# Semaphores cleared inside the following stage, constants loaded inside the stages

## What was changed

Each stage now has two stacks: its semaphores are in `sems`, its memory in `ctx`. At a stage's end `retire` releases the semaphores of the stage before it and puts its own aside, uncleared. GpSimd clears these at the head of its program in the following stage. Stages in which GpSimd had no program get one that does only this. The last stage's semaphores are cleared at the end in a block of their own, as before. `const_tiles` only reserves memory and names the transfers; the stage issues them on SyncE, and one engine waits for them: the norm loads the identity matrix behind its first tile of x, the gates load seven tables of the recurrent part behind their own four inputs, the attention projection loads the rope table first, and the sample queries load attention's eight tables behind their own transfer.

```diff
+retired = []
+def clear_retired(pool):
+    for _, handles in retired:
+        for s in handles:
+            pool.sem_clear(s)
+def retire(stack, handles):
+    while retired:
+        retired.pop()[0].close()
+    retired.append((stack, handles))
...
 # in every stage
-        used = []
+        used, sems = [], ExitStack()
...
-            used.append(ctx.enter_context(nc.semaphore(f"{tag}_{name}")))
+            used.append(sems.enter_context(nc.semaphore(f"{tag}_{name}")))
...
-        ctx.callback(clear_semaphores, nc, used)
+        ctx.callback(retire, sems, used)
         block = ctx.enter_context(nc.Block())
+        @block.gpsimd
+        def _(pool):
+            clear_retired(pool)
...
 # norm_rows
                 if m == 1:
                     sp.dma_start(gn[:], gain).then_inc(gain_in, 16)
+                    for dst, src in consts:
+                        sp.dma_start(dst, src).then_inc(consts_in, 16)
...
         def _(pe):
+            pe.wait_ge(consts_in, 16 * len(consts))
...
 # gate_rows
                 sp.dma_start(dst, src).then_inc(loaded, 16)
+            for dst, src in consts:
+                sp.dma_start(dst, src).then_inc(consts_in, 16)
...
+            dve.wait_ge(consts_in, 16 * len(consts))
             starts = slice(TP, T, DT)
...
 # att_project
         def _(sp):
+            for dst, src in consts:
+                sp.dma_start(dst, src).then_inc(consts_in, 16)
             for n in range(len(items)):
                 put(sp, n)
...
             h_rest(0)
             rests(0)
+            dve.wait_ge(consts_in, 16 * len(consts))
...
 # sample_queries
             sp.dma_start(qi_odd[:], qi_t[64:P, :, TP:T]).then_inc(odd_in, 16)
+            for dst, src in consts:
+                sp.dma_start(dst, src).then_inc(consts_in, 16)
+            sp.wait_ge(consts_in, 16 * len(consts))
...
 # build
-        def load_consts(stack, tag, names):
+        def const_tiles(stack, names):
             tiles = {n: sb(stack, f"c_{n}", list(a[n].shape)) for n in names}
-            done = stack.enter_context(nc.semaphore(f"{tag}_consts"))
-            with nc.Block() as block:
-                @block.sync
-                def _(sp):
-                    for n in names:
-                        sp.dma_start(tiles[n][:], a[n]).then_inc(done, 16)
-                    sp.wait_ge(done, 16 * len(names))
-            clear_semaphores(nc, [done])
-            return tiles
+            return tiles, [(tiles[n][:], a[n]) for n in names]
...
+        for stack, handles in retired:
+            clear_semaphores(nc, handles)
+            stack.close()
+        retired.clear()
```

More of the change, by code:

```diff
@@ L68, in _, with norm_rows @@
                 pool.sem_clear(s)
+retired = []
[7 more added lines that the diff above has]
+    retired.append((stack, handles))
 TG = 3
-def norm_rows(nc, tag, const, x_in, gain, h_t):
+def norm_rows(nc, tag, const, consts, x_in, gain, h_t):
     ident = const["ident"]
@@ L95, in norm_rows @@
         gain_in = sem("gain_in")
+        consts_in = sem("consts_in")
         sq_done = sem("sq_done")
@@ L444, in level_width, with gate_rows @@
     return (NT - 1) * P if b >= 16 else (TP if b >= 4 else T)
-def gate_rows(nc, const, h_t, w_gates, b_gates, m0, lb_logits, rows, cols, lb, one_lb, m_out):
+def gate_rows(nc, const, consts, h_t, w_gates, b_gates, m0, lb_logits, rows, cols, lb, one_lb, m_out):
     ident = const["ident"]
@@ L453, in sb @@
             return ctx.enter_context(nc.sbuf_tensor(f"g_{name}", shape, dt))
-        used = []
+        used, sems = [], ExitStack()
         def sem(name):
-            used.append(ctx.enter_context(nc.semaphore(f"g_{name}")))
+            used.append(sems.enter_context(nc.semaphore(f"g_{name}")))
             return used[-1]
@@ L624, in psum @@
             return ctx.enter_context(nc.psum_tensor(f"r_{name}", shape, F32))
-        used = []
+        used, sems = [], ExitStack()
         def sem(name):
-            used.append(ctx.enter_context(nc.semaphore(f"r_{name}")))
+            used.append(sems.enter_context(nc.semaphore(f"r_{name}")))
             return used[-1]
@@ L1368, with att_project @@
 KL = LAST
-def att_project(nc, const, h_t, w_att, w_att_i, q_all, kc_t, v_c, kd_t, v_d, qi_t, ki_t, w_i, outs):
+def att_project(nc, const, consts, h_t, w_att, w_att_i, q_all, kc_t, v_c, kd_t, v_d, qi_t, ki_t, w_i, outs):
     ident = const["ident"]
@@ L1381, in sb @@
             return ctx.enter_context(nc.sbuf_tensor(f"p_{name}", shape, dt))
-        used = []
+        used, sems = [], ExitStack()
         def sem(name):
-            used.append(ctx.enter_context(nc.semaphore(f"p_{name}")))
+            used.append(sems.enter_context(nc.semaphore(f"p_{name}")))
             return used[-1]
@@ L1623, in sb @@
             return ctx.enter_context(nc.sbuf_tensor(f"a_{name}", shape, dt))
-        used = []
+        used, sems = [], ExitStack()
         def sem(name):
-            used.append(ctx.enter_context(nc.semaphore(f"a_{name}")))
+            used.append(sems.enter_context(nc.semaphore(f"a_{name}")))
             return used[-1]
@@ L2575, in _, with sample_queries @@
             dve.wait_ge(snormed, 1)
-def sample_queries(nc, new, q_all, kc_t, v_c, kd_t, v_d, qi_t, ki_t, w_i):
+def sample_queries(nc, consts, new, q_all, kc_t, v_c, kd_t, v_d, qi_t, ki_t, w_i):
     with ExitStack() as ctx:
         qi_odd = ctx.enter_context(nc.sbuf_tensor("q_qi_odd", [64, 2, TS], F32))
-        used = [ctx.enter_context(nc.semaphore(f"q_{n}")) for n in ("odd_in", "steps", "copied")]
-        odd_in, steps, copied = used
-        ctx.callback(clear_semaphores, nc, used)
+        sems = ExitStack()
+        used = [sems.enter_context(nc.semaphore(f"q_{n}")) for n in ("odd_in", "steps", "copied", "consts_in")]
+        odd_in, steps, copied, consts_in = used
+        ctx.callback(retire, sems, used)
         block = ctx.enter_context(nc.Block())
+        @block.gpsimd
+        def _(pool):
+            clear_retired(pool)
         @block.sync
@@ L2622, in _, with attention_mixer @@
             dve.wait_ge(steps, n + 2)
-def attention_mixer(nc, sb, load_consts, const, a, h_mem, h_t, q_all):
+def attention_mixer(nc, sb, const_tiles, const, a, h_mem, h_t, q_all):
     with ExitStack() as st:
@@ L2637, in attention_mixer @@
         with ExitStack() as rt:
-            rc = dict(const, **load_consts(rt, "rope", ["rope"]))
-            att_project(nc, rc, h_t, a["w_att"], a["w_att_i"], q_all, kc_t, v_c, kd_t, v_d, qi_t, ki_t, w_i,
+            tiles, consts = const_tiles(rt, ["rope"])
+            att_project(nc, dict(const, **tiles), consts, h_t, a["w_att"], a["w_att_i"], q_all, kc_t, v_c, kd_t, v_d, qi_t, ki_t, w_i,
                         (a["kc"], a["vc"], a["kd"], a["vd"], a["ki"]))
         h_mem.close()
-        sample_queries(nc, new, q_all, kc_t, v_c, kd_t, v_d, qi_t, ki_t, w_i)
         with ExitStack() as rt:
-            rc = dict(const, **load_consts(rt, "attend", ["neg_future", "sel", "sel_sum", "sel_tok", "hot", "negs", "first_half", "second_half"]))
-            attention(nc, rc, a, new, q_all, kc_t, v_c, kd_t, v_d, qi_t, ki_t, w_i, neg_lam)
+            tiles, consts = const_tiles(rt, ["neg_future", "sel", "sel_sum", "sel_tok", "hot", "negs", "first_half", "second_half"])
+            sample_queries(nc, consts, new, q_all, kc_t, v_c, kd_t, v_d, qi_t, ki_t, w_i)
+            attention(nc, dict(const, **tiles), a, new, q_all, kc_t, v_c, kd_t, v_d, qi_t, ki_t, w_i, neg_lam)
 def build(nc, a):
@@ L2653, in sb @@
             return stack.enter_context(nc.sbuf_tensor(name, shape, dtype, side=side))
-        def load_consts(stack, tag, names):
+        def const_tiles(stack, names):
             tiles = {n: sb(stack, f"c_{n}", list(a[n].shape)) for n in names}
-            done = stack.enter_context(nc.semaphore(f"{tag}_consts"))
-            with nc.Block() as block:
-                @block.sync
-                def _(sp):
-                    for n in names:
-                        sp.dma_start(tiles[n][:], a[n]).then_inc(done, 16)
-                    sp.wait_ge(done, 16 * len(names))
-            clear_semaphores(nc, [done])
-            return tiles
-        const = load_consts(ctx, "all", ["ident"])
+            return tiles, [(tiles[n][:], a[n]) for n in names]
+        const, consts = const_tiles(ctx, ["ident"])
         gain = a["gains_row"]
@@ L2675, in build @@
         h_t = sb(h_mem, "h_t0", [P, KD, T])
-        norm_rows(nc, "n0", const, a["x"], gain_c[0, 0], h_t)
+        norm_rows(nc, "n0", const, consts, a["x"], gain_c[0, 0], h_t)
         mix_t = sb(mid_mem, "mix_t", [P, KD, T], side="right")
@@ L2679, in build @@
             names = ["level_masks", "neg_upper", "neg_tail", "row_mask", "col_mask", "reset", "sel4"]
-            rc = dict(const, **load_consts(rt, "rec", names))
+            tiles, consts = const_tiles(rt, names)
+            rc = dict(const, **tiles)
             rows = sb(rt, "rows", [H, 2, T])
@@ L2683, in build @@
```

(4 more changed lines are left out.)

## What the kernel has to compute

```python
for l in range(DEPTH):                                   # DEPTH = 2
    hp, hs = rms_norm(xp, g[0]), rms_norm(xs, g[0])
    if l % 2 == 0:
        mp, *st_p = rec_mixer(hp, seg_p, *zp, *prm)      # HGRN2 and mLSTM heads
        ms, *st_s = rec_mixer(hs, seg_s, state_hgrn[p], ...)
        mp, ms = mp @ w_out_rec[p], ms @ w_out_rec[p]
    else:
        mp, rows_p = prompt_attention(hp, w_in_att[p], lam, ...)
        ms, rows_s = sample_attention(hs, pos_s, page_table, ck, cv, ...)
        mp, ms = mp @ w_out_att[p], ms @ w_out_att[p]
    xp = xp + rms_norm(mp, g[1])
    xs = xs + rms_norm(ms, g[1])
    fp, bp = conv_ffn(rms_norm(xp, g[2]), ...)           # up, causal convolution, gate, down
    fs, bs = conv_ffn(rms_norm(xs, g[2]), ...)
    xp = xp + rms_norm(fp, g[3])
    xs = xs + rms_norm(fs, g[3])
```

## Where the time went without the edit

| what | value |
| --- | --- |
| time, median of 3 runs | 4014.15 us (4013.47 to 4015.43) |
| profiled execution: its own time | 4012.47 us |
| profiled execution: span, mean granted TensorE clock | 4010.8 us, 0.91 |
| busy share of the span | PE 87%, PEld 71%, DVE 48%, ACT 29%, POOL 24% |
| sample queries: SyncE's first DMA issue, end of VectorE's last instruction | 2301.53 us, 2305.73 us |
| SyncE's first issue of the program (identity matrix), and its next (first tile of x) | 0.88 us, 3.50 us |
| first weights of the attention projection: issue, first product on TensorE | 1966.18 us, 1970.61 us |
| first weights of the first FFN up: issue, first split by GpSimd | 1125.57 us, 1129.22 us |

### Its profile

The page is one execution under the profiler, slowest core; times in us unless marked ns, Lnnn a source line. Parts: engine busy times, 40 slices in busy tenths (PEclk is TensorE's granted clock), DMA queues, the critical chain, the costliest instruction groups (busy, mean ns, idle before and its releaser), DMA issues. The chain is left out here.

```text
span 4010.8 us, 52340 instructions
## 1 busy us (share of the span) xinstructions
PE 3483.5 (87%) x18274; PEld 2863.3 (71%) x18285; DVE 1918.7 (48%) x3316; ACT 1150.3 (29%) x2081; POOL 953.7 (24%) x918
## 2 busy tenths in 40 slices
PE   4889889885979999999799866885898699999998
PEld 4667666664779999888577723553366599999786
DVE  3145552123655455344445565799323655554344
ACT  2221222222511111143222144674254411111232
POOL 0000000000334443333111121121333243443332
PEclk9999999995989999999899765896898799999999
DMA  1111001101511111255221014363434311111454
GB/s 59 49 33 33 26 18 34 44 20 44 175 50 43 47 42 47 84 160 154 89 70 51 15 42 135 127 228 109 143 91 140 118 42 47 42 47 39 137 168 135
DMA packets 153899, 318.43 MB, mean 79 GB/s; under 512 B 22825, under 2 KB 73050, under 8 KB 153710
## 3 DMA queue, kind: packets, MB, share of 16 engines
q1 hardware_dynamic: 130414, 261.23, 20.7%
q0 software_dynamic: 16384, 44.06, 3.4%
q10 hardware_dynamic: 6912, 10.77, 0.8%
HBM read 287.49 MB, written 28.47 MB: 79 GB/s over the span
## 5 line engine op out<-in xcount | busy, mean ns | idle before, releaser
L57 PE MATMUL f_ps<-h,f_w 128*128 128x384 f32 (+1 forms) x2112 | 690.0, 327 | 27.2 <-POOL f_w L1270 27.2
L58 PE MATMUL f_ps<-h,f_w 128*128 128x384 f32 (+1 forms) x2112 | 687.9, 326 | 0.0
L59 PE MATMUL f_ps<-h,f_w 128*128 128x384 f32 (+1 forms) x2112 | 685.9, 325 | 0.0
L57 PEld LDWEIGHTS f_ps<-h,f_w 128*128 128x128 f32 x2112 | 398.0, 188 | 27.5 <-POOL f_w L1270 27.5
L58 PEld LDWEIGHTS f_ps<-h,f_w 128*128 128x128 f32 x2112 | 398.8, 189 | 0.0
L59 PEld LDWEIGHTS f_ps<-h,f_w 128*128 128x128 f32 x2112 | 398.4, 189 | 0.0
L1268 POOL TENSOR_TENSOR f_w<-f_w,f_one 128x1024 fp32r<-128x1024 f32 x88 | 210.8, 2396 | 577.2 <-PE f_ps L59 564.5
L387 DVE TENSOR_TENSOR d_w<-d_w 128x1024 fp32r<-128x1024 f32 x132 | 195.9, 1484 | 309.5 <-ACT d_w L326 308.5
L57 PE MATMUL d_psy<-d_w,d_l 128*128 128x512 f32 x792 | 310.9, 393 | 16.5 <-DVE d_w L387 16.5
L58 PE MATMUL d_psy<-d_w,d_l 128*128 128x512 f32 x792 | 310.0, 391 | 0.0
L59 PE MATMUL d_psy<-d_w,d_l 128*128 128x512 f32 x792 | 309.8, 391 | 0.0
(11 more groups left out here) (455 smaller groups left out, 6270.7 us busy)
## 6 DMA issues: line engine op xcount, KB each, us to landing
d_w<-in_w_down SPq DMA_DIRECT2D x132, 512.0 KB, 3.6
f_w<-in_w_up SPq DMA_DIRECT2D x88, 512.0 KB, 3.5
r_w<-in_w_rec SPq DMA_DIRECT2D x16, 1024.0 KB, 5.8
a_ring<-in_pool_ck POOLq DMA_DIRECT2D x64, 256.0 KB, 4.8
a_ring<-in_pool_ck SPq DMA_DIRECT2D x64, 256.0 KB, 4.4
a_ring<-in_pool_cv SPq DMA_DIRECT2D x64, 256.0 KB, 4.4
a_ring<-in_pool_cv POOLq DMA_DIRECT2D x64, 256.0 KB, 4.7
r_w<-in_w_out_rec SPq DMA_DIRECT2D x24, 512.0 KB, 3.7
```

What stands on the lines that cost most here:

```text
L57: pe.matmul(out, lhs[0], rhs[0], start=first, stop=False)
L58: pe.matmul(out, lhs[0], rhs[1], start=False, stop=False)
L59: return pe.matmul(out, lhs[1], rhs[0], start=False, stop=last)
```

## A guess before measuring

A serial gap at stage borders, neither TensorE nor a DMA queue, was taken as the bound there. Clears 16.6, barriers 5.7, constants 14.2, less 1.2, sum to 35.3 us: 4014.15 to 3979 us, expected 3968 to 3992.

## On the chip

The kernel now needs 0.75% less time.

The changed kernel took 3985.14 us (median; 3982.48 to 3987.55), the kernel before on the same chip 4014.01 us: a ratio of 0.9925, 95% interval 0.9910 to 0.9939, 28.9 us less. On another occasion it took 3985.09 us against 4018.01 us, a ratio of 0.9918 (0.9905 to 0.9932), 32.9 us less. The profiled execution took 3985.69 us with a span of 3984.0 us and a mean granted clock of 0.90.

The account below looks back on a forecast made before the run.

Parts of the forecast that it names:

- The borders: Between stages all engines stand for GpSimd's clears, barriers and constant loads; removing these saves 16.6, 5.7 and 14.2 us.
- Constants reaching over the sample queries: Before attention: its eight constants' issues and landing end some 2.5 us after the stage's own work, leaving 3.2 us gained.
- The first product of the attention projection: At the attention projection's start, 28 clears ahead of GpSimd's first cast may delay the first products by 1.2 us.
- Clears hidden under the first weights: In the FFN stages, GpSimd's clears ahead of its own first work fit under the wait for the first weights.
- Clears hidden in the second output projection: In the output projections, GpSimd's clears ahead of its own first work fit under the wait for the first weights.
- that a border's gain is the program's gain, less 1.2 us: Whole program: 16.6 + 5.7 + 14.2 us saved at borders, less 1.2 us in the attention projection, gives 35.3 us.
- The granted clock as the way to a slower end: In attention, two 100 us slices falling from 0.8 to 0.6 cost about 66 us, giving 4045 us; slower: 0.02.

## Afterwards

### Why the prediction was right, and where its sum was short

*The borders: right.* The prediction said that all engines stand while GpSimd clears, and then while constants load, and put 36.5 us on it: 16.6 for 268 clears, 5.7 for barriers, 14.2 for constants. In the traces the standing time at the borders and at the start fell from 51.3 to 14.0 us, by 37.2. With the clears moved alone it fell by 20.1 us (the prediction's figures for that part: 268 x 0.062 us and 11 barriers of 0.3, 19.9 us), with the constants moved alone by 17.2 us (14.2 us and eight barriers, 16.6 us). A clear took 0.065 us where 0.062 was estimated from one border. This is the main cause of the measured outcome: no work was taken away (VectorE was busy for 1918.7 us and then 1916.3), only standing time between stages. With the clears alone moved the kernel took 14.1 us less than before, with the constants alone 14.5 us, with both 28.9 and, in a second comparison, 32.9 us.

*Constants reaching over the sample queries: right.* It was predicted that their landing ends 2.5 us after the stage's own work; with the barriers and clears at this border its figures come to some 4.3 us gained. The constants reach 2.99 us over the work, and the border shrank by 4.3 us, from 7.31.

*The first product of the attention projection: right.* It was expected 1.2 us later, because GpSimd's cast waits behind 28 clears, and came 5.65 instead of 4.43 us after the first weight issue; with the clears alone moved it came after 5.65 us too. What the prediction left out is that the weights also land later beside the rope table: with the constants alone moved, and likewise with GpSimd's casts put ahead of its clears, it came after 5.07 us (in the latter 3.58 us from the weights' issue to ScalarE's first use, 2.93 before). In the change the two delays overlap.

*Clears hidden under the first weights: right for FFN up, not for the second FFN down.* In both FFN up stages the first product came 8.50 and 8.70 us after the first issue, as before (8.47 and 8.63). In the second FFN down it came after 6.73 us instead of 6.19, and after 6.73 to 6.74 us in every profile with the clears ahead of GpSimd's casts; with the casts first it took 6.12 and 6.15 us. Half a microsecond is lost here that the prediction put at nothing.

*Clears hidden in the second output projection: not settled.* About 3.6 us of clears put GpSimd's casts beside VectorE's weight splits there, and the first product came 7.80 us after the first issue instead of 6.18; some 0.95 us of that is the weights' own later arrival. But a second profile of the same kernel has 6.78 us and the clears alone moved 6.29, while with the casts first it took 6.94 and 7.00 us, so that the one profile is no measure of what the clears cost here.

*The step that was mis-sized: that a border's gain is the program's gain, less 1.2 us.* The sum was 35.3 us, and 28.9 and 32.9 were measured against 37.2 us of shorter borders, so that by the medians 4 to 8 us are missing, not 1.2. The intervals of the two gains (24 to 36 and 27 to 38 us) both hold the 35.3 us, and the second the 37.2 too, so that the missing part is not clear of noise by the times alone. In the profiles the loss is inside stages, most plainly in the attention projection (332.50 us of work before, 338.18 after). With the clears alone moved 6.0 us of the border time are missing (20.1 and 14.1), with the constants alone 2.7 (17.2 and 14.5). Neither of two suspects, the rope table beside the weights and the clears ahead of the casts, explains it: with the rope table loaded at the program's start the time was 0.9923 of the kernel before, and with the clears behind GpSimd's first casts 0.9916, beside 0.9918 for the change itself. What the traces do show in the attention projection is VectorE and GpSimd meeting at a change of weights, where TensorE then stood for 2.68 us instead of 1.80, and stretches of some 3.4 us at half the granted clock; both come and go between executions of one kernel. Part of the missing time is also only in the comparison: the kernel before took between 4010.1 and 4021.9 us over 23 runs with a median of 4016.8, and its one profile (4012.47 us) is from the short side. How much of the 4 to 8 us belongs to the change, and how much to this scatter, was not settled; that a share of every shortened gap goes to the granted clock is not excluded either.

*The granted clock as the way to a slower end* (two slices of attention falling from 0.8 to 0.6, 66 us) did not happen: the mean granted clock over attention is 0.78 in both profiles.

### What to carry to other kernels

Time in which every engine stands at a stage's border is in no busy share and in few chains of waits; it is found by going from the end of the last instruction of one stage to the first DMA issue of the next, and here its sum, 51.3 us in thirteen places, fell by 37.2, of which 29 to 33 us reached the program's time. Resetting state and loading tables cost little when an engine with no work yet does them inside the next stage, under that stage's first transfer; where they outlast it, the first product comes later (1.2 us in the attention projection, 0.5 us in the second FFN down). A gain of many small borders should be forecast with a few microseconds either way for the stages between them, and a single profile of before should be set beside the spread of its runs before its stages are compared with another's.

### What was not expected of the hardware

After a pause of 2.68 us at a change of weights TensorE's products of 512 columns started 0.43 us apart, and 0.23 us apart again some 3.4 us later. These are the two levels of 1.2 and 2.4 GHz. The length of the pause did not decide it: at the same place they kept 0.23 us after 1.80 us in the kernel before and after 2.66 us in a kernel with the clears behind GpSimd's casts, and went to 0.43 us after 1.80 us in a second profile of the changed kernel. The Trainium skill, TensorE: Matmul & The Clock Gate, section "Wait — 56ns, not 53.3ns?", gives 426.7 ns and 215.7 ns as the distance of such products at the two levels; the trace agrees at the lower level, with 0.43 us, and is some 5% longer at the upper, with 0.23 us.

Moved behind the clears, GpSimd's casts in the second output projection met VectorE's splits in the profile of the changed kernel. The timeline of the kernel after, where GpSimd works alone and then beside VectorE:

```profile
3023.69 0.51 POOL L341 CAST r_l<-q_all 128x384 fp32r<-128x384 f32 x1 [21.38 <-issue]
3024.28 0.99 POOL L343 TENSOR_TENSOR r_l<-q_all,r_l 128x384 fp32r<-128x384 f32 x1
...
3025.98 3.34 DVE L413 TENSOR_TENSOR r_w<-r_w 128x1024 fp32r<-128x1024 f32 x2 [7.80 <-ACT r_w L352]
...
3026.74 1.50 POOL L341 CAST r_l<-q_all 128x384 fp32r<-128x384 f32 x1
...
3028.32 1.86 POOL L343 TENSOR_TENSOR r_l<-q_all,r_l 128x384 fp32r<-128x384 f32 x1
```

GpSimd's cast went from 0.51 to 1.50 us and its subtraction from 0.99 to 1.86 us, and two splits of VectorE took 3.34 us, where one took 1.23 us in the kernel before with GpSimd already done. The Trainium skill, SBUF — State Buffer, section "SBUF: two separate sides", says that a VectorE operation with two inputs in SBUF and a GpSimd operation reading SBUF hold the shared ports one after the other; the trace agrees, with these durations.
